# Feed-forward rise: one 512-column pass over the high weights, with the two halves of a bank added on reading

### What is the reference?

```python
def conv_ffn(h, w_up, conv_w, conv_b, w_down):
    S_ = h.shape[1]
    u = h @ w_up
    up = jnp.pad(u, ((0, 0), (CONV_W - 1, 0), (0, 0)))
    u = conv_b + sum(conv_w[j] * up[:, j:j + S_] for j in range(CONV_W))
    gate, val = jnp.split(u, 2, axis=-1)
    return (jax.nn.silu(gate) * val) @ w_down

def second_block(...):
    ...
    for l in range(DEPTH_2):
        ...
        x = x + conv_ffn(rmsnorm_2(x, ffn_norm[l]), w_up[l], conv_w[l], conv_b[l], w_down[l])
    return rmsnorm_2(x, final_norm)
```

### What was edited?

The high and low activations of the rise are laid side by side in one tile. For each k, one matmul takes the high weights with both parts as 512 moving columns, so the high and low products land in the two halves of a full bank, and a second matmul adds low weights times high activations into the first half. Each output tile has a bank of its own (4 to 7). ScalarE copies the second halves out, VectorE adds them to the first halves in an instruction of its own, and then multiplies by the inverse norm. Two norm sums move to bank 3.

```diff
-        _, f_high, f_low = over(("before_f", [P, 44 * T], F32), ("f_high", [P, KT, T], F32R),
-                                ("f_low", [P, KT, T], F32R))
+        _, f_both = over(("before_f", [P, 44 * T], F32), ("f_both", [P, 2, KT, T], F32R))
+        f_high, f_low = f_both[:, 0, :, :], f_both[:, 1, :, :]
...
-            return banks[:, (4, 5, 4, 6, 5, 6, 6, 6)[norm], 0:T]
+            return banks[:, (4, 5, 4, 6, 5, 3, 6, 3)[norm], 0:T]
...
-                                mm = passes(banks[:, 4 + s, j * T:(j + 1) * T],
-                                            (lambda k: wh[:, k, :], lambda k: wl[:, k, :]),
-                                            (lambda k: f_high[:, k, :], lambda k: f_low[:, k, :]), k, k == 0,
-                                            k == KT - 1)
+                                bank = 4 + 2 * s + j
+                                nc.tensor.matmul(banks[:, bank, :].rearrange("p (h t) -> p h t", h=2), wh[:, k, :],
+                                                 f_both[:, :, k, :], start=(k == 0), stop=False,
+                                                 skip_group_check=True)
+                                mm = nc.tensor.matmul(banks[:, bank, 0:T], wl[:, k, :], f_high[:, k, :], start=False,
+                                                      stop=(k == KT - 1), skip_group_check=True)
...
+                def carry(i, s):
+
+                    made, carried = ((gate_made, gate_carried), (value_made, value_carried))[s]
+                    act.wait_ge(made, i + (f0 + 1))
+                    act.sem_inc(act_pass, 1)
+                    copy(ubuf[:, s, :, :], banks[:, 4 + 2 * s:6 + 2 * s, T:2 * T]).then_inc(carried, 1)
+
...
                 def ffn(i, first=False, last=False):
+                    carry(i, 0)
                     begin(i, 0, first)
                     if not last:
                         round_weights(slots[0], KT, (i + (fill[0] + 2)) * 16)
+                    carry(i, 1)
                     begin(i, 1, first)
...
-                STEP = 4
-
-                def take(i, s):
-
-                    made, taken = ((gate_made, gate_taken), (value_made, value_taken))[s]
-                    dve.wait_ge(made, i + (f0 + 1))
-                    V.tensor_tensor(ubuf[:, s, :, :], banks[:, 4 + s, :].rearrange("p (j t) -> p j t", j=2), over_tiles,
-                                    ALU.mult).then_inc(taken, 1)
+                STEP = 6
+
+                def take(i, s, count):
+
+                    carried, taken = ((gate_carried, gate_taken), (value_carried, value_taken))[s]
+                    parts = banks[:, 4 + 2 * s:6 + 2 * s, :].rearrange("p j (h t) -> p j h t", h=2)
+                    dve.wait_ge(carried, i + (f0 + 1))
+                    V.tensor_tensor(ubuf[:, s, :, :], parts[:, :, 0, :], ubuf[:, s, :, :], ALU.add).then_inc(dve_step, 1)
+                    dve.wait_ge(dve_step, count + (STEP // 2 * s + 1))
+                    V.tensor_tensor(ubuf[:, s, :, :], ubuf[:, s, :, :], over_tiles, ALU.mult).then_inc(taken, 1)
```

More of the change, by code:

```diff
@@ L359, in build @@
         gate_made, value_made = sem("gate_made"), sem("value_made")
+        gate_carried, value_carried = sem("gate_carried"), sem("value_carried")
         gate_begun, value_begun = sem("gate_begun"), sem("value_begun")
@@ L2206, in taps @@
                         if back == 1:
-                            dve.wait_ge(dve_step, count + (2 * s + 2))
+                            dve.wait_ge(dve_step, count + (STEP // 2 * s + 3))
                     ins.then_inc(done, 1)
@@ L2212, in ffn @@
                     count = i * STEP + step.n
-                    take(i, 0)
+                    take(i, 0, count)
                     taps(i, 0, count)
@@ L2216, in ffn @@
                         low_weights(slots[0], KT, ffn_split(l, "gate", i + 1))
-                    take(i, 1)
+                    take(i, 1, count)
                     taps(i, 1, count)
```

### What does the profiler show before the change?

How to read it: one execution, slowest core, us unless ns; L and a number is a source line. 1 busy time by engine, 2 the same in 40 slices (tenths; PEclk the granted TensorE clock), 3 DMA queues, 4 the chain that set the end, 5 groups by cost and what they waited for, 6 DMA issues and landing times.

```text
span 1659.8 us, 22349 instructions
## 1 busy us (share of the span) xinstructions
PE 1451.8 (87%) x8076; PEld 1082.5 (65%) x8076; DVE 1077.7 (65%) x2183; ACT 772.0 (47%) x1641; POOL 287.6 (17%) x292
## 2 busy tenths in 40 slices
PE   7999978699997778777778798899999897999997
PEld 3889977354442223222222498789999786899997
DVE  4768674667666667766765575437777765377774
ACT  3555522344444444444443534535555646355553
POOL 0011101354444434444434000000000000000000
PEclk9999989799999999999999999589999997999997
DMA  9456644999999999999999544024555340245451
GB/s 391 172 200 232 243 163 140 403 427 427 426 427 426 427 427 427 427 427 426 428 426 427 216 148 152 1 77 178 180 182 189 132 153 1 102 178 177 178 182 69
DMA packets 62433, 432.26 MB, mean 260 GB/s; under 512 B 7056, under 2 KB 7568, under 8 KB 12048
## 3 DMA queue, kind: packets, MB, share of 16 engines
q0 software_dynamic: 41472, 285.23, 41.4%
q1 hardware_dynamic: 20160, 145.37, 24.1%
q10 hardware_dynamic: 720, 0.62, 0.1%
HBM read 430.15 MB, written 1.05 MB: 260 GB/s over the span
## 4 chain that ended last, share of the span: by engine, by line
PE 50%; DMA 18%; ACT 7%; DVE 5%; issue 2%; POOL 0%; ACTq 0%; POOLq 0%; DVEq 0%; SPq 0%
PE banks L630 19%; DMA arena<-in_peer_uv,experts 15%; PE banks L985 15%; PE banks L1089 7%; PE banks L834 2%; ACT diag L1378 2%; DVE wlow L1565 2%; PE banks L804 1%; PE banks L662 1%; DMA tok_a<-in_peer_uv,experts 1%; PE banks L684 1%; ACT scores L1244 1%; ACT whigh L1131 1%; PE banks L788 1%; ACT L1370 1%
## 5 line engine op out<-in xcount | busy, mean ns | idle before, releaser
L985 PE MATMUL banks<-arena,diag 128*128 128x512 f32 x824 | 395.4, 612 | 94.5 <-ACT diag L1378 94.5
L985 PEld LDWEIGHTS banks<-arena,diag 128*128 128x128 f32 x824 | 145.2, 190 | 334.8 <-ACT diag L1378 212.7
L2065 DVE CUSTOM_DVE_ANT_0 arena<-arena,scores 128x1024 f32<-128x1024 f32 x206 | 252.6, 1226 | 169.1 <-DMA arena<-in_peer_uv,experts 161.3
L1565 DVE TENSOR_TENSOR wlow<-wring,whigh 128x1024 fp32r<-128x1024 f32 x234 | 275.7, 1220 | 106.2 <-ACT whigh L1131 106.1
L1131 ACT ACTIVATE whigh<-wring 128x1024 fp32r<-128x1024 f32 x234 | 233.9, 1048 | 134.6 <-DMA wring<-in_w_qkv_a 35.4
L1527 POOL DMA_INDIRECT arena<-in_peer_uv,experts x206 | 216.6, 1052 | 360.9 <-PE banks L985 272.0
L630 PE MATMUL banks<-f_high,whigh 128*128 128x256 f32 x720 | 206.6, 287 | 15.4 <-DVE f_low L1601 10.0
L630 PE MATMUL banks<-f_low,whigh 128*128 128x256 f32 x720 | 205.3, 285 | 0.0
L630 PE MATMUL banks<-f_high,wlow 128*128 128x256 f32 x720 | 205.3, 285 | 0.0
L1370 ACT ACTIVATE dots<-dots 128x1 f32<-128x1 f32 x256 | 51.6, 201 | 286.7 <-DVE dots L2065 286.4
L630 PE MATMUL banks<-a_high,whigh 128*128 128x256 f32 x528 | 158.5, 300 | 15.5 <-DVE a_low L1573 12.8
(11 more groups left out here) (250 smaller groups left out, 2490.3 us busy)
## 6 DMA issues: line engine op xcount, KB each, us to landing
wring<-in_w_up SPq DMA_DIRECT2D x44, 1024.0 KB
wring<-in_w_down SPq DMA_DIRECT2D x22, 1024.0 KB
wring<-in_w_in SPq DMA_DIRECT2D x17, 1024.0 KB
wring<-in_w_qkv_a SPq DMA_DIRECT2D x12, 1024.0 KB
arena<-in_w_mod SPq DMA_DIRECT2D x8, 1024.0 KB, 15.8
arena<-in_w_mod_t POOLq DMA_DIRECT2D x16, 512.0 KB, 5.0
hT<-in_w_mod_t POOLq DMA_DIRECT2D x16, 512.0 KB, 4.6
wring<-in_peer_w_q SPq DMA_DIRECT2D x8, 1024.0 KB
```

What stands on the lines that cost most here:

```text
L985: mm = nc.tensor.matmul(banks[:, 2 + 2 * b + half, :], diag[:, n % DIAGS, :], ring[n % RING][:, D + half * 512:D + (half + 1) * 512], star ...
L1565: V.tensor_tensor(low, w, high.bitcast(F32), ALU.subtract).then_inc(w_split, 1)
L2065: V.tensor_tensor_reduce(out=ring[n % RING][:, 0:D], in0=ring[n % RING][:, 0:D], in1=h2tok[:, b, :], scale=1.0, scalar=0.0, op0=ALU.mult, ...
```

### How fast was the old version?

| | before |
|---|---|
| median of 3 runs | 1649.19 us (1646.65 to 1656.75) |
| profiled execution, its own time | 1661.62 us |
| its span in the profile | 1659.8 us |
| mean granted TensorE clock | 0.957 |
| TensorE matmul busy | 1451.8 us, 87% |
| VectorE busy | 1077.7 us, 65% |
| ScalarE busy | 772.0 us, 47% |
| chain of waits, share of TensorE | 50% |

### What happened to the run time?

The edit cost 1.1% of the run time.

| | before | after |
|---|---|---|
| median of 4 runs each | 1652.97 us (1646.65 to 1662.71) | 1674.53 us (1672.49 to 1676.58) |
| ratio to before, 95% interval | | 1.0112 (1.0085 to 1.014) |
| profiled execution, its own time | 1661.62 us | 1672.49 us |
| its span | 1659.8 us | 1670.7 us |
| mean granted TensorE clock | 0.957 | 0.956 |

By the ratio the change costs 1652.97 x 0.0112 = 18.5 us (14.0 to 23.1); the two medians, of four runs each, lie 21.6 us apart. The profiled execution of before was a long one of its kind: its first feed-forward layer begins to take sums at 1126.22 us, against 1119.90 us in the kernel after.

What follows compares the result with a forecast made beforehand. TensorE was taken to bound the feed-forward loops, until added VectorE work passed it: 17.4 us less 7.9 us of slack, 9.5 us a layer. Two layers gave 16 to 19 us, hence 1666 us, range 1654 to 1677.

Steps and rivals of the forecast that it cites:

- the likeliest class: Whole kernel: slower by over 1%, chance 0.52, against 0.42 for within 1% and 0.06 for faster by over 1%.
- VectorE's loop is nearly full behind a TensorE that is always busy: Feed-forward loops: TensorE sets 17.28 us a step, VectorE's own loop is about 16.40 us.
- the copies on ScalarE are free: Feed-forward step: two added ScalarE copies near 0.59 us fit ScalarE's idle time.
- the matmuls save nothing where VectorE sets the step: Feed-forward step: VectorE's loop, about 18.0 us, passes TensorE's, so whatever TensorE gains is lost as waiting.
- a saving up to 0.8 us a step: Rise matmuls: nothing saved if double width costs twice; up to about 0.8 us a step if part is overhead.
- The way it named to end not slower: Feed-forward loops: adds overlap the waits for ScalarE, TensorE keeps the loop, step near 16.5 us, kernel 1641 us.
- The slack: VectorE's waits for the rounded down weights, which follow TensorE: 7.9 us in nine steps, 0.88 us a step.
- The sum for one layer: One feed-forward layer: eleven steps add 17.4 us on VectorE, about nine absorb 7.9 us, leaving 9.5 us, ends included.

### Why was the prediction right, and where it was off?

The prediction was 1666 us with a range of 1654 to 1677 us, and slower by over 1% as the likeliest class. From the 1649.19 us that it started from, that is 16.8 us of loss. Measured were 1674.5 us and a ratio of 1.0112 (1.0085 to 1.014), 18.5 us; the interval reaches below 1%, so the class is likely and not certain.

**The main cause.** The change puts two more VectorE instructions into every step, 2 x 0.71 = 1.42 us of work. VectorE works in program order and waits in each step for ScalarE's bias pass (26.9 us for 18 waits, before and after alike), and had only about 1.0 us of slack a step to take them. The regular step went from TensorE's 17.28 us to VectorE's 17.65 us, and where there was hardly any slack, in the first two steps of a layer and at its end, 1.2 to 1.5 us was paid each time. Shown twice: the kernel before with nothing but these two instructions added has loops (from the first take of a layer to the first matmul of its last down product) of 189.10 and 189.12 us, where the changed kernel has 189.25 and 188.93 us and the kernel before 181.7 us; and the changed kernel without its two additions falls to 0.9982 (0.9957 to 1.0007) of the kernel before.

**That VectorE's loop is nearly full behind a TensorE that is always busy: right.** Busy time said 89.57 us of 120 us; the waits said otherwise. The kernel before with one more instruction a step kept TensorE's step and ended at 1.0019 (0.9995 to 1.0042); with two it ended at 1.0081 (1.0059 to 1.0103).

**That the copies on ScalarE are free: right.** With the copies kept and only the additions left out, nothing of the loss remained: the loops lasted 180.13 and 179.96 us.

**That the matmuls save nothing where VectorE sets the step: right, and there was little to save.** The prediction left open a saving up to 0.8 us a step, an estimate that no measurement had behind it. With the additions out of the way TensorE's step was 17.06 us, so the saving is 0.22 us: the double-width pass costs nearly twice a 256-column one. The way it named to end not slower, 16.5 us a step and 1641 us, was out of reach even without the additions.

**Terms that were mis-sized.** VectorE's loop was put at 16.40 + 2 x 0.79 = 18.0 us; it measured 17.65 us. An addition with its wait costs 0.71 to 0.72 us, the wait being about 0.03 us behind the instruction's end instead of 0.1 us, and the loop without them is then 17.65 - 1.42 = 16.2 us. The slack was read too small, at 7.9 / 9 = 0.88 us a step, because one of the nine waits, 0.17 us, belongs to a step in which VectorE was still catching up with TensorE (16.47 us from one gate's take to the next). That wait and the next, in the kernel before:

```profile
1483.80 2.36 DVE L1565 TENSOR_TENSOR wlow<-wring,whigh 128x1024 fp32r<-128x1024 f32 x2 [0.17 <-ACT whigh L1131]
1501.11 2.36 DVE L1565 TENSOR_TENSOR wlow<-wring,whigh 128x1024 fp32r<-128x1024 f32 x2 [1.00 <-ACT whigh L1131]
```

The eight regular steps waited 7.69 us, 0.96 us each, and without the wait an instruction starts another 0.08 us sooner (0.60 us behind the start of the one in front of it, which lasts 0.68 us). That makes 17.28 - 0.96 - 0.08 = 16.2 us again, about 1.0 us of slack.

The sum for one layer was 11 x 1.58 us of new work less 9 x 0.88 us of slack, 9.5 us. The loops grew by 7.5 and 7.3 us. In the second layer the gate's takes give the parts: 1.46 us in the first step (15.89 to 17.35 us), 1.19 us in the second (16.47 to 17.66 us), 3.20 us in the next eight (0.40 us each, where the sum had 0.70 us in nine) and 1.46 us from the last gate's take to the last down product (11.19 to 12.65 us). The loops alone would have given 15 us.

**What the sum did not hold.** After each loop TensorE runs a last down product of 48 matmuls, and it now waits longer for it. The timeline of TensorE, first and second layer, first before, then after (idle time in brackets):

```profile
1307.93 0.36 PE L1089 MATMUL banks<-g_high,whigh 128*128 128x256 f32 x1 [2.33 <-DVE wlow L1565]
...
1635.34 0.55 PE L1089 MATMUL banks<-g_high,whigh 128*128 128x256 f32 x1 [2.26 <-DVE wlow L1565]
```

```profile
1309.15 0.55 PE L1092 MATMUL banks<-g_high,whigh 128*128 128x256 f32 x1 [5.13 <-DVE wlow L1577]
...
1645.35 0.55 PE L1092 MATMUL banks<-g_high,whigh 128*128 128x256 f32 x1 [4.95 <-DVE wlow L1577]
```

And the windows view of these two products, first before, then after:

```profile
1307.93:1313.90 5.97, 5.97 (x48) 5.77 (x48) 3.26 (x3) 3.45 (x4) 0.00 (x0) 1.00 0.30 124
1635.34:1642.70 7.36, 7.36 (x48) 7.16 (x48) 0.99 (x1) 0.00 (x0) 0.00 (x0) 0.79 0.00 0
```

```profile
1309.15:1316.60 7.45, 7.44 (x48) 7.24 (x48) 3.26 (x3) 3.33 (x4) 0.00 (x0) 0.78 0.01 2
1645.35:1653.58 8.23, 8.21 (x48) 8.01 (x48) 0.99 (x1) 0.00 (x0) 0.00 (x0) 0.69 0.01 2
```

The idle time itself lies inside the loop as counted here. After some 5 us of it the product begins at the lower of the two clock levels (its first matmuls start 0.21 us apart, later ones 0.12 us; mean granted clock 0.78 and 0.69) and takes 7.4 and 8.2 us; before, after 2.3 us of idle, it took 6.0 us at 1.00 and 7.4 us at 0.79. That is 2.3 us more in these two traces. Loops and last products together make 7.5 + 7.3 + 2.3, about 17 us, of 18.5 us (14.0 to 23.1). The other traces point the same way: with each take done twice in the kernel before, 4.8 us of idle and products of 8.5 us in both layers (clock 0.66); in the three kernels with at most one more instruction a step, 2.6 to 3.6 us of idle and products of 6.0 to 7.5 us. But the last products were not separated by a run of their own, and a few traces do not give their mean. So the sum was 4.2 us too large in the loops and left out some 2.3 us behind them; that its total came so near is in part luck. The middle values of the changed kernel (18.5 us) and of the kernel with VectorE's work alone (13.4 us) differ too; their intervals overlap, and their loops are equal, so no cause is claimed for that.

### What carries over to other kernels?

Read the slack of an engine that is not the bottleneck from its waits and not from its busy share: a wait for work that it has itself just released belongs to its loop, and only the wait that follows the bottleneck is slack (here about 1.0 us, out of 4.5 us idle a step: 105.00 - 77.90 us in a stretch of 105 us). Average it over steps that the bottleneck sets, and not over the first ones, where the other engine may still be behind. Here work up to that slack was nearly free, and beyond it an instruction counted in full: VectorE's step was 16.94 us with one addition and 17.65 us with two. Before paying another engine for a saving on the bottleneck, find how large the saving is with the payment left out; here it was 0.22 us a step against 1.42 us.

### What did the runs show of the hardware?

In the changed kernel without its additions, a matmul of 512 fp32r columns with one of 256 took 0.353 us a pair when streamed without a gap, where three of 256 columns took 0.36 us in the kernel before, at a granted clock of 1.00. Behind short waits, in the kernel after, 30 matmuls went through in 1546.20 - 1541.00 = 5.20 us, which makes 15 pairs at 0.347 us; reading the price there overstated the saving nearly twofold. Why the pairs differ was not tried.

Two VectorE instructions of 128x512 start 0.72 us apart in the kernel after when the second waits for the first (1551.48 and 1552.20 us). Four of them that do not wait for one another start 0.60 us apart, (2.48 - 0.69) / 3, in the kernel before:

```profile
1642.74 2.48 DVE L2238 TENSOR_TENSOR xT<-banks,xT 128x512 f32<-128x512 f32 x4 [6.41 <-PE banks L1089]
```

The Trainium skill, "VectorE: DVE Perf Modes", section "The DRAIN you can't avoid", says from a row of eight copies that a semaphore after each costs nothing extra; here the wait cost 0.12 us, and the measurement decides. The same page's section on the TRN2 errata gives 691 ns for an fp32 tensor-tensor addition of 512 elements; the trace agrees with 0.68 to 0.69 us.

The last down product of a layer, 48 matmuls behind a wait, stands twice in each of six traces. After 4.8 to 5.1 us of idle (four products) TensorE's clock had fallen each time, with a mean of 0.66 to 0.78 over the product. After 2.3 to 3.6 us (eight products) it had fallen in six, to a mean of 0.77 to 0.80, and stood at 1.00 in two. The Trainium skill, "TensorE: Matmul & The Clock Gate", section "What's actually happening", says that an idle array drops to 1.2 GHz and that how many matmuls then run slow varies from run to run; the two products of the kernel before, 6.0 us with no slow matmul and 7.4 us with some, after 2.33 and 2.26 us of idle, agree.
